# The 16x16 block substitution of an RWKV-7 recurrence, moved from GpSimd to VectorE in slices

### What does this kernel compute?

```python
def step(state, inp):
    r_t, w_t, k_t, v_t, a_t, b_t = inp
    sa = jnp.einsum('bhvk,bhk->bhv', state, a_t)
    state = (state * w_t[:, :, None, :] + sa[..., None] * b_t[:, :, None, :]
             + v_t[..., None] * k_t[:, :, None, :])
    return state, jnp.einsum('bhvk,bhk->bhv', state, r_t)
...
y = _rwkv7_recurrence(r_h, heads(decay), k_h, v_h, -kk, kk * a_h)
```

### What was edited?

POOL keeps the clearing of `blocks_inverted`, its diagonal of ones, the copy and the expansion. VectorE does the 15 steps. The steps for groups 2k and 2k+1 stand in VectorE's order in eight places, two steps (four operations, each waiting for the one before) in each: slots 4 to 8 of group 2k-2 and slots 0 to 2 of group 2k-1. The first substitution stands whole ahead of group -1.

```diff
+            def substitution_steps(k, j0, j1):
+
+                lt = blocks[:, k % 2, :].rearrange("q (i j) -> q j i", j=BLOCK)
+                inv = solved[:, k % 2, 0, :].rearrange("q (j i) -> q j i", i=BLOCK)
+                if j0 == 0:
+                    dve.wait_ge(cleared, k + 1)
+                    dve.wait_ge(gathered[k % 2], 16 * (k // 2 + 1))
+                for j in range(j0, min(j1, BLOCK - 1)):
+                    c, n = j + 1, BLOCK - 1 - j
+                    part = term[:, 0:c * n].rearrange("q (c n) -> q c n", n=n)
+                    chain.link(v.tensor_tensor(part, inv[:, 0:c, j:j + 1].to_broadcast([CHUNK, c, n]),
+                                               lt[:, j:j + 1, c:BLOCK].to_broadcast([CHUNK, c, n]), ALU.mult))
+                    ins = v.tensor_tensor(inv[:, 0:c, c:BLOCK], inv[:, 0:c, c:BLOCK], part, ALU.add)
+                    if j < BLOCK - 2:
+                        chain.link(ins)
+                    else:
+                        ins.then_inc(stepped, 1)
+
+            STEP_SLOTS = (4, 5, 6, 7, 8, 9, 10, 11)
+
+            def steps_in(n, slot):
+
+                at_slot = slot if n % 2 == 0 else SLOTS + slot
+                k = n // 2 + 1
+                if n >= 0 and k < 2 * PAIRS and at_slot in STEP_SLOTS:
+                    j = 2 * STEP_SLOTS.index(at_slot)
+                    substitution_steps(k, j, j + 2)
+
...
                 def features_in(slot):
+                    steps_in(n, slot)
                     if front:
                         feature_step(ahead // G + 1, SLOTS * (ahead % G) + slot)
...
             split.lo(dve, at["K", 1])
+            substitution_steps(0, 0, BLOCK)
             for n in range(-1, GROUPS):
                 group(n)
...
-                chain.link(nc.gpsimd.memset(solved[:, k % 2, 0, 0:BLOCK * BLOCK:BLOCK + 1], 1.0))
-                pool.wait_ge(gathered[k % 2], 16 * (k // 2 + 1))
-                for j in range(BLOCK - 1):
-                    c, n = j + 1, BLOCK - 1 - j
-                    part = term[:, 0:c * n].rearrange("q (c n) -> q c n", n=n)
-                    chain.link(nc.gpsimd.tensor_tensor(part, inv[:, 0:c, j:j + 1].to_broadcast([CHUNK, c, n]),
-                                                       lt[:, j:j + 1, c:BLOCK].to_broadcast([CHUNK, c, n]), ALU.mult))
-                    chain.link(nc.gpsimd.tensor_tensor(inv[:, 0:c, c:BLOCK], inv[:, 0:c, c:BLOCK], part, ALU.add))
+                nc.gpsimd.memset(solved[:, k % 2, 0, 0:BLOCK * BLOCK:BLOCK + 1], 1.0).then_inc(cleared, 1)
+                pool.wait_ge(stepped, k + 1)
```

More of the change, by code:

```diff
@@ L764, in recurrence_stage @@
             [sem(n + str(j)) for j in range(2)] for n in ("packed", "gathered", "substituted", "unpacked", "scattered"))
-        pchain = sem("pool_chain")
+        pchain, cleared, stepped = sem("pool_chain"), sem("cleared"), sem("stepped")
         own_mm, own_out = sem("own_maps_mm"), sem("own_maps_out")
@@ L1855, in substitute @@
             def substitute(k):
-                lt = blocks[:, k % 2, :].rearrange("q (i j) -> q j i", j=BLOCK)
                 inv = solved[:, k % 2, 0, :].rearrange("q (j i) -> q j i", i=BLOCK)
```

### Where does the old version spend its time?

The page is one execution under the profiler, slowest core; times in us unless marked ns, Lnnn a source line. Parts: engine busy times, 40 slices in busy tenths (PEclk is TensorE's granted clock), DMA queues, the critical chain, the costliest instruction groups (busy, mean ns, idle before and its releaser), DMA issues. The chain is left out here.

```text
span 1134.3 us, 29743 instructions; the slowest of 8 cores (1118.0 to 1134.3 us)
## 1 busy us (share of the span) xinstructions
PE 1022.4 (90%) x11208; PEld 780.6 (69%) x11208; DVE 609.2 (54%) x978; ACT 501.6 (44%) x781; POOL 262.3 (23%) x689
## 2 busy tenths in 40 slices
PE   5998999999799999989999998996875989879995
PEld 4876687878587777767767776774654767657773
DVE  2312356555273555545555554574553667568886
ACT  3211133433444545443535353443543555647773
POOL 1000100000015555444555555550440100000000
PEclk9999899999899999998999998999886999989998
DMA  7611313120253222221122212227641768549991
GB/s 197 180 38 38 80 38 75 38 56 2 72 126 78 44 43 44 40 42 23 36 42 42 43 37 43 43 42 238 230 133 65 268 218 270 194 131 289 321 336 74
DMA packets 147786, 123.35 MB, mean 109 GB/s; under 512 B 71216, under 2 KB 120128, under 8 KB 147648
## 3 DMA queue, kind: packets, MB, share of 16 engines
q1 hardware_dynamic: 144240, 109.99, 34.3%
q0 software_dynamic: 2112, 6.75, 2.5%
q10 hardware_dynamic: 1296, 4.72, 1.3%
HBM read 114.61 MB, written 6.83 MB: 107 GB/s over the span
## 5 line engine op out<-in xcount | busy, mean ns | idle before, releaser
L257 PE MATMUL PS<-x_high,high 128*128 128x512 f32 (+2 forms) x544 | 220.3, 405 | 5.6 <-DVE low L244 5.6
L259 PE MATMUL PS<-x_high,low 128*128 128x512 f32 (+2 forms) x544 | 199.7, 367 | 0.0
L258 PE MATMUL PS<-x_low,high 128*128 128x512 f32 (+2 forms) x544 | 199.5, 367 | 0.0
L244 DVE TENSOR_TENSOR low<-late_raw,high 128x1024 fp32r<-128x1024 f32 (+1 forms) x113 | 135.2, 1205 | 62.1 <-ACT high L238 59.1
L238 ACT CAST high<-late_raw 128x1024 fp32r<-128x1024 f32 (+1 forms) x113 | 115.9, 1033 | 73.1 <-PE PS L259 49.2
L257 PEld LDWEIGHTS PS<-x_high,high 128*128 128x128 f32 x544 | 103.9, 191 | 38.1 <-issue 16.5
L244 DVE TENSOR_TENSOR low<-raw,high 128x1024 fp32r<-128x1024 f32 x53 | 65.2, 1230 | 104.7 <-ACT high L238 104.6
L1868 POOL TENSOR_TENSOR substitution_term<-blocks_inverted,blocks 64x15 f32<-64x15 f32 (+7 forms) x240 | 89.8, 374 | 133.0 <-DMA blocks<-maps_out 100.6
L259 PEld LDWEIGHTS PS<-x_high,low 128*128 128x128 f32 x544 | 104.1, 191 | 17.6
L258 PEld LDWEIGHTS PS<-x_low,high 128*128 128x128 f32 x544 | 104.5, 192 | 9.9 <-issue 0.5
L1870 POOL TENSOR_TENSOR blocks_inverted<-blocks_inverted,substitution_term 64x15 f32<-64x15 f32 (+7 forms) x240 | 85.9, 358 | 34.7 <-POOL substitution_term L1868 0.4
(11 more groups left out here) (298 smaller groups left out, 1956.4 us busy)
## 6 DMA issues: line engine op xcount, KB each, us to landing
raw<-in_w_in SPq DMA_DIRECT2D x53, 512.0 KB, 4.8
late_raw<-in_w_ffn_in SPq DMA_DIRECT2D x31, 512.0 KB, 11.1
late_raw<-in_w_ffn_out SPq DMA_DIRECT2D x16, 512.0 KB, 10.1
late_raw<-in_w_ckv SPq DMA_DIRECT2D x14, 512.0 KB, 7.6
more_raw<-in_w_ffn_in SPq DMA_DIRECT2D x9, 512.0 KB, 10.6
raw<-in_xT SPq DMA_DIRECT2D x8, 512.0 KB, 8.8
maps_out<-update_maps SPq DMA_DIRECT2D x32, 128.0 KB, 4.3
late_raw<-in_w_co SPq DMA_DIRECT2D x8, 512.0 KB, 5.3
```

Of the source, the lines that this page charges most:

```text
L244: self.nc.vector.tensor_tensor(low, self.view(self.raw, self.raw_of[n], shape), high, ALU.subtract).then_inc(self.lo_out, 1)
L257: mm(out, left[0], right[0], start=start, stop=False)
L258: mm(out, left[0], right[1], start=False, stop=False)
L259: return mm(out, left[1], right[0], start=False, stop=stop)
```

### How long did it take before?

| | |
|---|---|
| median of 3 runs | 1136.24 us (1133.97 to 1216.82) |
| the profiled execution | 1136.08 us, span 1134.3 us on the slowest core |
| cores' spans | 1118.0 to 1134.3 us |
| busy, of the span | PE 90%, DVE 54%, ACT 44%, POOL 23% |
| POOL, product of the substitution | 240 operations, mean 374 ns |
| POOL, sum of the substitution | 240 operations, mean 358 ns |
| 400 to 700 us, PE busy | 99.65, 95.14 and 96.01 us of each 100 |
| 700 to 800 us, PE busy | 85.19 us of 100 |
| DVE busy, 400 to 800 us | 55.04, 52.20, 54.10 and 53.95 us of each 100 |

### Did it help?

Slower: a run takes 8.5% more time than it did.

The changed kernel takes 1237.05 us (median of 4 runs, 1221.43 to 1245.55), the kernel before beside it 1136.95 us. The ratio is 1.0845, 95% interval 1.0794 to 1.0897: slower by 8.5%, about 96 us. Each of the two medians has one slow execution in it (1245.55 and 1216.82 us), and the ratio goes by the other executions alone. The profiled execution took 1235.34 us.

The account below looks back on a forecast made before the run. TensorE was taken to set the recurrence's pace, stalled by late VectorE answers. Stalls of 42 us plus 6 us for the first substitution made 48 us, less 6 us overlapping POOL waits: 1178 us predicted, range 1150 to 1206 us.

Parts of the forecast that it names:

- the sum: Whole kernel: 42 us for the pairs plus 6 us for the first substitution, 48 us, less 6 us; predicted 1178 us.
- the three places in the odd group: VectorE's order, odd groups of the recurrence: the places there add little; no size given.
- One operation costs 0.2 us and 0.1 us until the next: VectorE's chained operations of 15 to 64 elements: 1.2 us for each place of four, 9 us for a whole substitution.
- The five places in front of `joined`: Even group's last state to odd group's `joined`: 6 us added, about 3.7 or perhaps 2 uncovered; 42 us over 15 pairs.
- The first substitution, whole ahead of the recurrence: Ahead of the first `key_maps`: a 9 us substitution, less 3 us for VectorE's idle time there, costs 6 us.
- Nothing is gained on the way through DRAM: POOL's copy and the way out and back: steps end about when they did or later, so no gain.
- The 6 us that I took off: Recurrence: some new stalls fall into waits for POOL that were already there; 6 us off the 48 us.
- The other side: VectorE's dependent steps cost 0.15 us, hide in idle time, end ahead of POOL's; about 1120 us; no separate chance given.

### Why was the prediction wrong?

The prediction was 1178 us, slower, in a range of 1150 to 1206 us. The direction and the place of the loss were right; the size was half of what came, and the measured 1237 us lies outside.

**The main cause of the measured outcome**: 20 of the 30 small operations stand in VectorE's fixed order between an even group's last state and the odd group's first `joined`, the VectorE answer that TensorE waits for with only its transposes to fill in. When those 20 alone were left out of the changed kernel, the time fell from 1237 to 1157 us (ratio to the kernel before 1.0845 to 1.0207), and TensorE's wait for `joined` on core 1 fell from 43.4 to 4.0 us, where the kernel before had 5.4.

**The step that failed**: the sum had TensorE's stalls in it and nothing for TensorE's clock behind each stall, and it put the three places in the odd group at nothing. The stalls that it did count were nearly right. For the recurrence, from the first to the last `join16`, the forecast comes to 36 us more (42 for the stalls, less 6), and core 1 shows 81 us more (490 to 571):

| part, core 1 | forecast | measured |
|---|---|---|
| waits for `joined` and `carry` (five places) | 42 us | 48.0 us (1.7 to 49.7) |
| wait for `turned_inverse` (three places in the odd group) | 0 | 8.1 us (2.8 to 10.9) |
| waits for POOL's expansion | -6 us | -7.0 us (13.7 to 6.7) |
| waits for `low` in the last groups, not followed further | 0 | 7.1 us |
| the same products, busy for longer at a lower clock | 0 | 26.1 us (462.0 to 488.1) |

Other waits make up the rest, -1 us.

Point by point:

- *One operation costs 0.2 us and 0.1 us until the next.* Right: 0.16 to 0.26 us, and 0.1 us to the next.
- *The five places in front of `joined` uncover 3.7 us in one pair of groups and perhaps 2 in the next, 42 us in all.* Right as a stall: some 4 and 2.3 to 2.9 us, 48 us in all. As a price of these places it was too small: with unused operations in these five places of the kernel before, the time rose by 76 us, since the lower clock comes with the stalls.
- *The three places in the odd group add little.* Wrong. They delay `turned_inverse`, the next answer in the chain, and unused operations in these three places alone made the kernel 2.5% slower (interval 2.1 to 2.9%). I had counted slack per place in a group that arrives on time, and not that each link of the chain has a deadline of its own.
- *The first substitution, whole ahead of the recurrence, costs 6 us.* Right: the stretch from VectorE's last receptance operation to the first `join16` grew by 7.7 us on core 1 (13.3 to 21.0 us).
- *Nothing is gained on the way through DRAM.* Right: the steps ended later than POOL's had, by as much as the chain slipped. The 6 us that I took off for stalls that fall into waits for POOL were about right.
- *TensorE's clock, which the sum left out.* Behind the waits of 2 to 3 us the trace shows a granted clock of 0.50 for about 6 us each; over the recurrence it fell from 0.98 to 0.91. With 260 unused products put into 13 of the waits, the clock came back to 0.97 and the kernel took 1220 instead of 1237 us, so the low clock follows from the waits. Its own price is smaller than the 26 us: the recurrence got shorter by 8 us in the mean of the cores, and by 15 us on core 1, where TensorE's own products took 25 us less, but idle time and unused products together 9 us more than the idle time had been (92 and 83 us), since VectorE's answers still came late.
- *The other side, dependent steps of 0.15 us that hide in idle time.* It didn't come: they took 0.3 us.

Not all of the 96 us is explained. The recurrence and the first substitution make 81 + 8 us, and the fastest execution of the changed kernel, 1221.43 us with no core over 1219.9, is about that much slower. In the profiled execution, 1235.34 us, cores 6 and 7 came to the last receptance operation 17 and 24 us later than before, with a granted clock of 0.76 to 0.84 in stages that the change doesn't touch (50 to 200 us), and core 3 lost another 11 us behind the recurrence. Why is open.

Whether another placement would do is open too. With the steps of two of the five places moved behind `joined`, the wait for `joined` was nearly gone (1.2 us), but POOL's expansion came too late and `join16`, the first link of the next group, waited 70.7 us for it; that kernel took 1265 us in its one run. The substitution has an earliest start (the gathered blocks) and a latest end (some 10 us of copy, transfers and expansion before the next pair), and neither of the two placements tried fits between them without holding up TensorE.

### What carries over to other kernels?

An engine that is half idle is not free: moving work to it costs whatever the operation delays in its program order, so for each place look up the next result that the pacing engine waits for and how long its filler lasts, link by link. An engine that has little else to do can be the right one for a slow dependent chain: POOL took 374 and 358 ns an operation where VectorE took 221 and 199, and TensorE waited for it for only 13.7 us of the recurrence on core 1. And after a stall of the tensor engine look at the granted clock behind it, which can add busy time to the stall.

### What did the runs show of the hardware?

- One wait of 2.63 us was followed by about 6 us at a granted clock of 0.50, and each of the 15 waits for `joined` on core 1 had a stretch at 0.50 with it or behind it. Unused products in 13 of the waits took the clock over the recurrence from 0.91 to 0.97.
- VectorE and POOL can slow each other on operations of two tensors. VectorE's 64-row product and sum took 221 and 199 ns on average where POOL only copied and expanded, 270 and 245 ns where POOL did its own substitution in the same stretch; their operands lay in other tiles, so that a part of this may be the tiles. The other way round, in the kernel before, POOL's sum of 64x63 elements took 0.57 us beside a VectorE operation of 128x512 elements (at 639.6 us, core 3) and 0.30 us 2.4 us later with no VectorE operation at its start.
